# Two-layer hybrid trunk on one core: router on the raw residual in quarters, blocks in turn after the experts, gate applied to the groups' sums, residual added by an identity product

### Which function is being tuned?

```python
def rms_norm(x, gain):
    y = x * lax.rsqrt(jnp.mean(x * x, axis=-1, keepdims=True) + NORM_EPS)
    return y * gain

def moe_ffn(h, w_router, router_bias, w_gate, w_up, w_down):
    aff = jax.nn.sigmoid(ht @ w_router)
    biased = (aff + router_bias).reshape(T, N_EXPERT_GROUPS, EXPERTS_PER_GROUP)
    best = argmax of the groups' sum of their two highest biased values
    # two experts inside the best group, weights aff normalised to sum 1 -> combine
    for e in range(N_EXPERTS):
        he = jax.nn.silu(ht @ w_gate[e]) * (ht @ w_up[e])
        y = y + combine[:, e:e + 1] * (he @ w_down[e])

for l in range(DEPTH):
    sh1, sc1, g1, sh2, sc2, g2 = split(c_act @ w_mod[l] + b_mod[l])
    h = rms_norm(x, norm_mix[l]) * (1 + sc1) + sh1
    ...                                   # three mixers -> mix
    x = x + g1 * (mix @ w_out[l])
    h2 = rms_norm(x, norm_ffn[l]) * (1 + sc2) + sh2
    x = x + g2 * moe_ffn(h2, w_router, router_bias, moe_w_gate[l], moe_w_up[l], moe_w_down[l])
return rms_norm(x, norm_final)
```

### Which lines change?

At the router: the residual's four quarters (block by half) are turned as they are updated, without being normalised. The router's weights are scaled by (1 + sc2) times the norm's gain (`wrs`), the shift's own product with the router is made once (`rsh`, `shr`), and the row's scale is applied to the 16 sums of each token after `rsum`. The normalised rows are needed for the gather alone; the low part of block 1 is made by GpSimd, that of block 0 by VectorE between the group choice and the rank. Two products that nobody reads go from `rsum`, and the ones ahead of `h2T` too; `rank` has one of them in the first layer and three in the second, where it had two. At the experts' end: VectorE multiplies each group's sum by the second gate before it is split (`sum_gated`); the residual is added in PSUM by a product with the identity (`residual_in`), so that the bank is only copied to the residual; the order is both halves of block 0, then both of block 1, and squares, row scales and, at the very end, the scaling and the store go by halves of a block.

```diff
@@ -93,9 +93,9 @@
     for s in mixed_steps(l):
         p += step_banks(s)
     p += [("ys0", "a"), ("ys1", "a"), ("yu0", "v"), ("yu1", "v")] + rows_of(2) + [("mT0", "a"), ("mT1", "a"), ("mT2", "a")]
-    p += [("gm0", "v"), ("gm1", "v")] + fold_of(2) + [("gv0", "v"), ("gv1", "v")]
-    p += [(f"out{i}", "v") for i in range(4)] + rows_of(3)
-    p += [(f"h2T{j}", "av"[j % 2]) for j in range(4)] + [("route", "v")] + fold_of(3) + [("rsum", "v"), ("rank", "v")]
+    p += [("gm0", "v"), ("gm1", "v")] + fold_of(2) + [("rsh", "v"), ("gv0", "v"), ("gv1", "v")]
+    p += [(f"out{i}", "v") for i in range(4)] + [(f"xT{i}", "aaav"[i]) for i in range(4)]
+    p += [("route", "v"), ("rsum", "v")] + rows_of(3) + [("rank", "v")] + fold_of(3)
     p += [(f"hs{k}", "av"[k % 2]) for k in range(KD)] + [("combs", "v")] + [(f"pT{i}", "a") for i in range(3)]
...
@@ -781,30 +795,28 @@
                     for _ in range(n):
                         mm(banks[i % 8][:], con(C_IDENT, P), con(C_BLK, 512), start=True, stop=True)
 
-                def to_T(prefix, n):
-
-                    if n == 2:
-                        unread(f"{prefix}0", 2 if l < DEPTH - 1 else 4)
-                    elif l:
-                        unread(f"{prefix}0", 6)
-                    b = [fill(l, f"{prefix}{j}") for j in range(4)]
+                def to_T():
+
+                    if l:
+                        unread("hT0", 6)
+                    b = [fill(l, f"hT{j}") for j in range(4)]
                     for t in range(TB):
-                        pe.wait_ge(s_xn, (l * 2 + n - 1) * TB + t + 1)
-                        for k in range(KD):
-                            at = k % 2 * SEQ + t * P
-                            last = nc.tensor.transpose(b[k // 2][:, at:at + P], xn[:, t, k * P:(k + 1) * P], con(C_IDENT, P))
-                            if t and k % 2:
-                                done(f"{prefix}{k // 2}", last)
+                        pe.wait_ge(s_xn, l * TB + t + 1)
+                        for half in range(2):
+                            for i in range(4):
+                                k = 4 * half + i
+                                last = nc.tensor.transpose(b[2 * t + half][:, i * P:(i + 1) * P], xn[:, t, k * P:(k + 1) * P], con(C_IDENT, P))
+                            done(f"hT{2 * t + half}", last)
 
                 if l:
                     vectors()
-                    to_T("hT", 1)
+                    to_T()
                 else:
                     first_rows(0), first_rows(1)
                     vectors()
                     mod(0), mod(1)
                     first_rows(2)
-                    to_T("hT", 1)
+                    to_T()
                     mod(2)
                     first_rows(3)
...
@@ -1121,6 +1133,12 @@
                 emptied(l, "yu1")
                 headsums("gm", yT)
                 next_fold(2)
+                b = fill(l, "rsh")
+                emptied(l, "mod7")
+                pe.wait_ge(s_router, 32)
+                for k in range(KD):
+                    last = mm(b[:, 0:E], modc[:, 16 + k:17 + k].to_broadcast([P, P]), wrt[:, k, 0:E], start=k == 0, stop=k == KD - 1)
+                done("rsh", last)
                 pe.wait_ge(s_yv, l * 2 + 1)
                 headsums("gv", ysq)
 
...
@@ -1129,36 +1147,55 @@
                 for half in range(2):
                     slot(1 + half, 3)
                 outs = {(half, t): fill(l, f"out{2 * half + t}") for half in range(2) for t in range(TB)}
-                for ks in (range(0, 5), range(5, KD)):
-                    if ks[0]:
-                        pe.wait_ge(s_mixT, l + 1)
-                    for (half, t), b in outs.items():
-                        for k in ks:
-                            last = mm(b[:], actT[:, k, t * P:(t + 1) * P], ring[:, 1 + half, k, :], start=k == 0, stop=k == KD - 1)
-                        if ks[0]:
-                            done(f"out{2 * half + t}", last)
-                next_rows(3)
-                to_T("h2T", 2)
-                emptied(l, "h2T2")
-                emptied(l, "h2T3")
-                pe.wait_ge(s_router, 32)
-                b = fill(l, "route")
-                for half in range(2):
+                def out_products(half, t, ks):
+
+                    b = outs[half, t]
+                    for k in ks:
+                        last = mm(b[:], actT[:, k, t * P:(t + 1) * P], ring[:, 1 + half, k, :], start=k == 0, stop=k == KD - 1)
+                    return last
+
+                def residual_T(half, t, b):
+
+                    n = 2 * half + t
+                    pe.wait_ge(s_xq, l * 4 + n + 1)
+                    for i in range(4):
+                        last = nc.tensor.transpose(b[:, i * P:(i + 1) * P], xs[:, t, (4 * half + i) * P:(4 * half + i + 1) * P], con(C_IDENT, P))
+                    done(f"xT{n}", last)
+
+                for half, t in outs:
+                    out_products(half, t, range(0, 5))
+                pe.wait_ge(s_mixT, l + 1)
+                for half, t in outs:
+                    done(f"out{2 * half + t}", out_products(half, t, range(5, KD)))
+                    if (half, t) == (1, 0):
+                        residual_T(0, 0, fill(l, "xT0")), residual_T(0, 1, fill(l, "xT1"))
+                residual_T(1, 0, fill(l, "xT2"))
+                pe.wait_ge(s_wr, l + 1)
+
+                def routed(b, half):
+
                     for n in range(4):
-                        last = mm(b[32 * n:32 * n + 32, 0:SEQ], wrt[:, 4 * half + n, :], actT[:, 4 * half + n, :], start=half == 0, stop=half == 1)
-                done("route", last)
-                next_fold(3)
+                        last = mm(b[32 * n:32 * n + 32, 0:SEQ], wrs[:, 4 * half + n, :], xsT[:, 4 * half + n, :], start=half == 0, stop=half == 1)
+                    return last
+
+                emptied(l, "xT0")
+                emptied(l, "xT1")
+                b3, b = fill(l, "xT3"), fill(l, "route")
+                routed(b, 0)
+                residual_T(1, 1, b3)
+                emptied(l, "xT2")
+                emptied(l, "xT3")
+                done("route", routed(b, 1))
                 b = fill(l, "rsum")
-                for _ in range(2):
-                    mm(b[:], con(C_IDENT, P), con(C_BLK, 512), start=True, stop=True)
                 emptied(l, "route")
                 for t in range(TB):
                     last = mm(b[:, t * E:(t + 1) * E], logit[:, t * P:(t + 1) * P], con(C_FOLD, E), start=True, stop=True)
                 done("rsum", last)
+                next_rows(3)
 
 
                 b = fill(l, "rank")
-                for _ in range(2):
+                for _ in range(1 if l < DEPTH - 1 else 3):
                     mm(b[:], con(C_IDENT, P), con(C_BLK, 512), start=True, stop=True)
                 pe.wait_ge(s_grp, l + 1)
                 mm(b[:, 0:4], before[:], group_of(0), start=True, stop=True)
...
@@ -1167,6 +1204,7 @@
                 for t in range(TB):
                     last = mm(b[:, 8:12], ones16[:], group_of(t), start=t == 0, stop=t == TB - 1)
                 done("rank", last)
+                next_fold(3)
 
                 def gathered(out_, k, slots):
 
@@ -1177,8 +1215,16 @@
                     return last
 
                 pe.wait_ge(s_perm, l + 1)
-                pe.wait_ge(s_xlo, (l + 1) * TB)
-                for k in range(KD):
+                pe.wait_ge(s_xhi, (l + 1) * TB)
+                hold()
+                b = fill(l, "hs0")
+                for z in (xn_hi, xn_lo):
+                    if z is xn_lo:
+                        pe.wait_ge(s_xlo, (l + 1) * TB)
+                    for t in range(TB):
+                        last = mm(b[:], z[:, t, 0:P], perm[:, t, 0:GROUPS * P], start=z is xn_hi and not t, stop=z is xn_lo and t == TB - 1)
+                done("hs0", last)
+                for k in range(1, KD):
                     b = fill(l, f"hs{k}")
                     done(f"hs{k}", gathered(b[:], k, slice(0, GROUPS * P)))
                 pe.wait_ge(s_count, l + 1)
...
@@ -1272,7 +1318,7 @@
                     g = n // PER_GROUP
                     pe.wait_ge(s_dlo, split_counts(l, n // 2, n % 2, 1))
                     if n % PER_GROUP == 0 and g:
-                        pe.wait_ge(s_ylo[0], 2 * (l * GROUPS + g))
+                        pe.wait_ge(s_yz[0], 2 * (l * GROUPS + g))
                     down(n, 0)
                     with pe.If(over[g] > 0):
                         down(n, 1)
...
@@ -1297,11 +1343,15 @@
 
                 def unsorted(block_, n, first=False, last_=False):
 
-                    half, t = n // 2, n % 2
+                    t, half = n // 2, n % 2
                     for low in range(2):
                         last = mm(banks[4 + n][:], permT[:, block_, t * P:(t + 1) * P], sums_of(block_, half, low),
                                   start=first and not low, stop=last_ and low == 1)
                     return last
+
+                def residual_in(n):
+
```

(186 more changed lines are left out.)

91 lines of the change are left out of this document (51 added, 40 removed).

### What does the profiler show before the change?

The page is one execution under the profiler, slowest core; times in us unless marked ns, Lnnn a source line. Parts: engine busy times, 40 slices in busy tenths (PEclk is TensorE's granted clock), DMA queues, the critical chain, the costliest instruction groups (busy, mean ns, idle before and its releaser), DMA issues.

```text
span 930.7 us, 15845 instructions
## 1 busy us (share of the span) xinstructions
PE 840.2 (90%) x5971; PEld 622.6 (67%) x5971; DVE 651.2 (70%) x1273; ACT 379.4 (41%) x666; POOL 60.5 (7%) x70
## 2 busy tenths in 40 slices
PE   3899799999889789999988999989989889999994
PEld 0686565588844577777767876568874367777772
DVE  2354897455465689999947779755537579999974
ACT  2110201155223377777721020134513348777751
POOL 0000230220000000000000023131000000000000
PEclk9999699999799899999999999999979889999997
DMA  8999766920024259999787976720000508999951
GB/s 319 377 310 308 284 204 222 321 93 3 2 92 173 98 184 357 357 357 359 267 292 219 329 247 204 271 92 3 3 2 0 181 1 292 363 356 357 367 190 45
DMA packets 135145, 197.75 MB, mean 212 GB/s; under 512 B 14241, under 2 KB 87699, under 8 KB 135059
## 3 DMA queue, kind: packets, MB, share of 16 engines
q1 hardware_dynamic: 133906, 195.50, 61.0%
q10 hardware_dynamic: 1152, 1.05, 0.5%
HBM read 194.44 MB, written 1.05 MB: 210 GB/s over the span
## 4 chain that ended last, share of the span: by engine, by line
PE 25%; issue 21%; DVE 3%; POOL 1%; DMA 1%; ACT 0%; ACTq 0%; DVEq 0%; POOLq 0%
PE bank L817 5%; PE bank L836 4%; PE bank L1137 3%; PE bank L985 3%; PE bank L703 1%; PE bank L1191 1%; PE bank L1192 1%; PE bank L1193 1%; PE bank L995 1%; DMA rwkv_rows<-attention_room 1%; PE bank L1302 1%; PE bank L1014 1%; POOL rwkv_rows L1613 1%; PE bank L885 1%; PE bank L1016 0%
## 5 line engine op out<-in xcount | busy, mean ns | idle before, releaser
L2113 DVE TENSOR_TENSOR gate_up_low<-weight_ring,gate_up_high 128x1024 fp32r<-128x1024 f32 x128 | 150.2, 1217 | 10.3 <-ACT gate_up_high L1490 10.3
L1490 ACT ACTIVATE gate_up_high<-weight_ring 128x1024 fp32r<-128x1024 f32 x128 | 131.2, 1056 | 56.6 <-DMA weight_ring<-in_moe_w_up_dram 43.3
L1191 PE MATMUL bank<-gate_up_high,slot_T_high 128*128 128x512 f32 x256 | 104.5, 408 | 1.7 <-ACT permutation_T L1521 1.7
L1192 PE MATMUL bank<-gate_up_low,slot_T_high 128*128 128x512 f32 x256 | 101.7, 397 | 0.0
L1193 PE MATMUL bank<-gate_up_high,slot_T_low 128*128 128x512 f32 x256 | 101.4, 396 | 0.0
L817 PE MATMUL bank<-activations_T,weight_ring 128*128 128x256 f32 x416 | 94.4, 390 | 3.6 <-ACT activations_T L1374 2.0
L836 PE MATMUL bank<-weight_ring,activations_T 128*128 128x384 f32 (+2 forms) x256 | 95.4, 528 | 2.1 <-DMA weight_ring<-in_w_in_dram 2.1
L817 PEld LDWEIGHTS bank<-activations_T,weight_ring 128*128 128x128 f32 x416 | 81.3, 196 | 15.5 <-issue 3.9
L836 PEld LDWEIGHTS bank<-weight_ring,activations_T 128*128 128x128 f32 x256 | 48.8, 194 | 42.6 <-issue 18.3
L2113 DVE TENSOR_TENSOR down_low<-weight_ring,down_high 128x1024 fp32r<-128x1024 f32 x64 | 75.6, 1222 | 0.3 <-ACT down_high L1496 0.3
L1496 ACT ACTIVATE down_high<-weight_ring 128x1024 fp32r<-128x1024 f32 x64 | 67.7, 1058 | 14.7 <-DMA weight_ring<-in_moe_w_down_dram 14.7
(11 more groups left out here) (332 smaller groups left out, 1376.5 us busy)
## 6 DMA issues: line engine op xcount, KB each, us to landing
modulation_ring<-in_w_mod_dram SPq DMA_DIRECT2D x44, 1024.0 KB, 6.1
weight_ring<-in_moe_w_gate_dram SPq DMA_DIRECT2D x64, 512.0 KB, 4.8
weight_ring<-in_moe_w_up_dram SPq DMA_DIRECT2D x64, 512.0 KB, 6.0
weight_ring<-in_moe_w_down_dram SPq DMA_DIRECT2D x32, 1024.0 KB, 6.2
weight_ring<-in_w_in_dram SPq DMA_DIRECT2D x9, 2048.0 KB, 11.0
weight_ring<-in_w_out_dram SPq DMA_DIRECT2D x4, 2048.0 KB, 10.5
weight_ring<-in_w_mod_dram SPq DMA_DIRECT2D x4, 1024.0 KB, 11.4
weight_ring<-in_w_in_dram SPq DMA_DIRECT2D x2, 1608.0 KB, 9.6
```

What stands on the lines that cost most here:

```text
L1191: mm(out_, a_hi, b_hi, start=start, stop=False)
L1192: mm(out_, a_hi, b_lo, start=False, stop=False)
L1490: A(parts(gu_hi[j], 4 * c)[part], parts(ring[:, j], 4 * c)[part], ACT.Copy).then_inc(s_guhi[c], 1)
L2113: tt(lo, w, hi.bitcast(F32), ALU.subtract).then_inc(lo_sem, 1)
```

### How fast was the old version?

| what | value |
|---|---|
| time, median of 3 runs | 935.23 us (930.53 to 936.13) |
| the profiled execution: its own time | 932.52 us |
| the profiled execution: span | 930.7 us |
| TensorE matmul busy | 840.2 us, 90% |
| VectorE busy | 651.2 us, 70% |
| ScalarE busy | 379.4 us, 41% |
| GpSimd busy | 60.5 us, 7% |
| HBM read | 194.44 MB, 210 GB/s over the span |

### Faster or slower?

Faster: a run takes 0.83% less time than it did.

The changed kernel takes 926.32 us (median of 20 runs, 921.85 to 935.21) beside 934.76 us for the kernel before, timed with it in 20 runs: ratio 0.9917, interval 0.9891 to 0.9942. It is faster by 0.8%, or about 8 us, half of the 16.3 us that were forecast. The profiled execution took 925.66 us and has a span of 923.7 us.

What follows compares the result with a forecast made beforehand. The prediction took chains of short steps handing over between engines to bound the kernel where the change acts, with TensorE idle or on unread products. 13 + 7.3 - 4 = 16.3 us saved gave 919 us, range 909 to 928.

Steps and rivals of the forecast that it cites:

- The router's shorter chain: Router: only one quarter turned and copied after the last update; 6.5 us saved per layer, 13 in all.
- From the last quarter of the residual to the folded sums: Router, layer 2: 14.5 us before the change, 3.8 of them two unread identity products; estimated 5 to 6 us.
- From the sums to the experts: Router: group choice untouched, a low part of about 1.2 us put in on VectorE; GpSimd's other one may be late.
- the charge for VectorE: Experts' stage: VectorE gets 1.4 us more per group and is nearly full; charged 1.5 to 2 us per layer.
- The first layer's end: First layer's experts' end: squares, scales and turns of block 0 run under block 1; 4 us less.
- The rival named in the prediction: Experts and router: gating paid in full, lower clock, late GpSimd; savings used up, about 940 us; chance of slower 0.04.

### Why was the prediction wrong?

**What held.** The forecast was 919 us, 16.3 us under the kernel before: 13 us at the router, 7.3 us at the experts' ends, less 4 us for more work on VectorE among the experts. The router's shorter chain brought what it was meant to: the experts start 8.1 us earlier in the first layer, and from the output projection to the experts the second layer takes 7.7 us less, 15.8 us together. The end gained 3.9 us where 3.3 were forecast.

The sizes inside the router's sum were off in both directions. From the last quarter of the residual to the folded sums 5 to 6 us were forecast to remain; 3.6 and 4.0 us did, in the first and the second layer, instead of 15.6 and 14.5 before the change. From the sums to the experts no more than 1.2 us was charged, for the low part of block 0's normalised rows on VectorE, and the changed kernel needed 21.4 and 21.1 us instead of 17.2 and 18.9. In the first layer 0.8 us of that is this low part, 1.6 us the permutation, whose first operation took 2.37 us instead of 0.75 while GpSimd made block 1's low part, and 1.4 us the gathers and what follows them, at a granted clock of 0.84 instead of 1.00. In the second layer 1.8 us are three unread products that stood ahead of the rank when the group choice was ready, and 0.6 us the permutation.

**The step that failed: the charge for VectorE.** The prediction added two multiplications of 0.69 us per group to VectorE, read that VectorE waited 6.1 us in the stage, and charged 1.5 to 2 us per layer. The experts' stage (first product to last down product) grew by 4.4 us in the first layer and 7.4 in the second, 11.8 in all against the 4 forecast. That is the main cause of the small gain, and it is shown: with the gating of groups 0 to 2 left out, the stages fell from 154.0 and 155.7 us to 150.0 and 152.7; with the gating and the identity product undone they took 149.1 and 149.3 us, against 149.6 and 148.2 before the change; with those multiplications made twice they took 163.9 and 164.4 us. So these multiplications themselves cost 4.0 and 3.0 us, 7.0 of the 11.8. (In the first layer 4.0 us and the 0.9 of the identity product, told below, come to more than 4.4, as the kernel before had the stage's first eight products at 0.63 us.) Idle time of an engine summed over a stage is no reserve for work that is put at one point of it: in the kernel before, VectorE did not wait at all for the hidden values at the three group ends of either layer, and the idle time lay in the other experts' rounds. At the group's end the next down product waits for VectorE. The first group's end in layer 1, in the kernel before and then in the changed one:

```profile
379.42 0.41 DVE L2256 TENSOR_TENSOR hidden_T_low<-bank,hidden_T_high 128x256 fp32r<-128x256 f32 x1
...
379.98 0.47 PE L1191 MATMUL bank<-down_high,hidden_T_high 128*128 128x512 f32 x1 [0.47 <-DVE hidden_T_low L2256]
```

```profile
368.02 1.28 DVE L2340 TENSOR_TENSOR slot_T<-bank,gate_rows 128x512 f32<-128x512 f32 x2
...
368.74 1.23 ACT L1618 ACTIVATE slot_T_high<-slot_T 128x512 fp32r<-128x512 f32 x2 [0.24 <-DVE slot_T L2340]
...
371.49 1.29 DVE L2347 TENSOR_TENSOR slot_T_low<-slot_T,slot_T_high 128x512 fp32r<-128x512 f32 x2
...
372.69 0.42 DVE L2334 TENSOR_TENSOR hidden_T_low<-bank,hidden_T_high 128x256 fp32r<-128x256 f32 x1
...
373.25 0.47 PE L1237 MATMUL bank<-down_high,hidden_T_high 128*128 128x512 f32 x1 [1.66 <-DVE hidden_T_low L2334]
```

VectorE goes without a pause from the gating through the weights' low parts and the sum's low part to the hidden values' low part, for which the down product waits 1.66 us; before the change it was 0.47 us. Over the three group ends of this layer the waits rose from 0.47, 0.53 and 0.54 us to 1.66, 1.42 and 1.63, which is 3.2 us, and without the gating they were 0.42, 0.39 and 0.45. In the second layer they rose by 4.2 us. Part of it is order: with all work kept but the sum's split moved to the end of the round, the stages were 2.3 and 1.4 us shorter.

**Two terms that were missing.** The identity product for the first bank of the residual stands on TensorE ahead of the last expert's down products, whose last one starts 9.4 us instead of 8.5 us after that of the expert before: 0.9 us per layer. And a wait can cost a second time, which makes up part of the second layer's growth. In the second layer one group's end of the changed kernel had a wait of 2.36 us, and the clock granted to TensorE fell behind it:

```profile
804.00:808.00 4.00, 1.80 (x7) 1.53 (x8) 4.00 (x6) 3.30 (x6) 0.00 (x0) 0.94 1.08 351
808.00:812.00 4.00, 4.00 (x13) 3.11 (x13) 3.96 (x6) 3.01 (x3) 0.00 (x0) 0.63 0.43 103
```

Here the columns are the stretch, the busy times of PE, PEld, DVE, ACT and POOL, the granted clock, and DMA. Some waits are followed by the lower level of 1.2 GHz and others are not: one of 1.86 us was, in the kernel with the gating of groups 0 to 2 left out, and one of 1.89 us was not, in the kernel with two unread products instead of six. What decides it was not tried. So this part of the second layer's growth does not belong to the multiplications alone: without them its stage still took 152.7 us, 3.4 us more than with the whole gate part undone, of which 0.9 is the identity product. The Trainium skill, in "TensorE: Matmul & The Clock Gate", section "What's actually happening", says that the throttled clock is the default and that activity releases it. The products of 0.63 us behind such a wait, and of 0.40 once TensorE had been busy again, agree.

**The first layer's end.** Forecast were 4 us less, measured 2.0. The step failed on TensorE's queue: block 0 was normalised at 483.7 us, but its turns stood behind six unread identity products until 486.2. With two of them the stretch was another 2.1 us shorter (12.6 us), close to the forecast 4.

**Layer 2's mixers** took 2.8 us more, which nothing in the prediction had. Of that, 1.7 us are the projection's first twenty products, 6.24 us instead of 4.55, at a granted clock of 0.73; the run with fewer unread products had full clock there and needed 204.3 us for the stretch instead of 209.7. In the other runs it lay between 206.0 and 209.5 us, and the two ends of that range both had the slow start. So the stretch varies between executions by as much as the 2.8 us, and no cause in the change is shown for it.

**The rival named in the prediction** was that VectorE paces the experts and the gating is paid in full, with the lower clock behind. The added gating was in fact paid in full at the groups' ends, at 3 to 4 us per layer. The rival's other parts came true in part: the 32 gather products of the first layer took 9.6 us instead of 7.7, nine of them at the lower clock where none had been, while in the second layer they took 9.2 us as before; GpSimd's low part was ready before the gathers needed it, but held up the permutation. Together this did not use up the router's gain.

**What the gate part is worth.** The gating and the identity product cost 4.9 and 6.4 us in the two stages and give back 0.6 us at the first layer's end and 2.3 us at the last. The kernel without it took 919.78 us, the one with it 926.32; the router and the order of the blocks carry the gain.

### What carries over to other kernels?

Before moving work onto an engine, look at the one point where it will stand and at who waits there next; the engine's idle time over the stage says nothing about that point. Work that saves a chain at the end of a loop but is made in every round must be weighed by the rounds: here 2.9 us were bought with 11.3 us. When a chain gets shorter, the unread products that filled it must be cut with it, since they soon stand in front of what they were waiting for: six of them held up a transpose by 2.4 us, three of them the rank by 1.8.

### What did the runs show of the hardware?

A wait of TensorE can cost more than twice its length: 3.9 us more work on VectorE raised TensorE's idle time in the first layer's experts by 4.1 us and lengthened the stage by 9.9 us, and the mean granted clock in it fell from 1.00 to 0.96.

VectorE and GpSimd, both subtracting float32 from SBUF to SBUF, hindered each other: two VectorE operations of 128x1024 took 3.46 us instead of 2.35, and one GpSimd operation of 128x512 took 2.2 us. The Trainium skill, in "SBUF — State Buffer", section "SBUF: two separate sides", says that the two share a pair of ports by an exclusive lock, taken for a whole instruction by a VectorE operation with two SBUF inputs or by a GpSimd one. The longest single low part in that run, 2.33 us where 1.22 is usual, agrees with an operation that had to stand and wait. So does the permutation in the changed kernel: its first operation took 2.37 us instead of 0.75 and ended 0.5 us after GpSimd's subtraction.

Cutting the unread products from six to two did not lower the clock of the projection behind them: it was 1.00 there. With six it was 0.52 to 0.63 in the changed kernel, but full in the kernel before (the first twenty products took 4.55 us), so the trace does not show that the number of them decides it.
